# Stick-breaking attention: the scores of two heads made together, with their products in turn

### What is the reference?

```python
def stick_breaking_attention(q, k, v):
    s_len = q.shape[1]
    scale = 1.0 / math.sqrt(q.shape[-1])
    qf = q.astype(jnp.float32) * scale
    ...
    for start in range(0, s_len, Q_BLOCK):
        end = start + Q_BLOCK
        z = jnp.einsum("bqhd,bkhd->bhqk", qf[:, start:end], kf[:, :end])
        ...
        causal = s_idx < t_idx
        log_keep = jnp.where(causal, jax.nn.log_sigmoid(-z), 0.0)
        log_after = lax.cumsum(log_keep, axis=3, reverse=True) - log_keep
        a = jnp.where(causal, jnp.exp(jax.nn.log_sigmoid(z) + log_after), 0.0)
        outs.append(jnp.einsum("bhqk,bkhd->bqhd", a, vf[:, :end]))
    return jnp.concatenate(outs, axis=1).astype(q.dtype)

def hybrid_mixer(h, w_in, conv_w, conv_b, conv_ln_g, conv_ln_b, w_conv_out, w_att_out, w_o):
    b, s, _ = h.shape
    proj = h @ w_in
    glu_in, qkv, gates = jnp.split(proj, [2 * CONV_WIDTH, 2 * CONV_WIDTH + 3 * ATT_WIDTH], axis=-1)
    u_val, u_gate = jnp.split(glu_in, 2, axis=-1)
    u = u_val * jax.nn.sigmoid(u_gate)
    u = causal_depthwise_conv(u, conv_w, conv_b)
    u = jax.nn.silu(layernorm(u, conv_ln_g, conv_ln_b))
    y_conv = u @ w_conv_out
    qkv = qkv.reshape(b, s, 3, N_HEADS, HEAD_DIM)
    o = stick_breaking_attention(qkv[:, :, 0], qkv[:, :, 1], qkv[:, :, 2])
    y_att = o.reshape(b, s, ATT_WIDTH) @ w_att_out
    g_conv, g_att = jnp.split(gates, 2, axis=-1)
    merged = jax.nn.sigmoid(g_conv) * y_conv + jax.nn.sigmoid(g_att) * y_att
    return merged @ w_o
```

### Which lines change?

`score_pair` makes the scores of two heads in one step: first the mask products of both heads, then for each block of keys and each of the three half products the even head's matmul and right after it the odd head's. It is used for heads 2 and 3, 4 and 5, 6 and 7; heads 0 and 1 are made as before. The loop on each engine goes by pairs (a, b). On TensorE it was, for each head, suffix sums, `stick_out` of the head before, a gate tile, and the scores of the head after next; it is now, for a pair, suffix sums of a, gate, suffix sums of b, `stick_out(a)`, scores of the next pair, `stick_out(b)`, gate. The lists of ScalarE and VectorE are set in the matching order. The arithmetic, the buffers and the number of taps and products in the loop are the same.

```diff
--- before.py
+++ after.py
@@ -692,16 +692,23 @@
             prepare("gates", 0)
             gate_tile(0)
             soft(1)
-            for h in range(HEADS):
-                weight(h)
-                if h:
-                    head_out(h - 1, qk_hi, pv_done, o_hi)
-                prepare("gates", h + 1)
-                if h + 1 < HEADS:
-                    gate_tile(h + 1)
+            for a in range(0, HEADS, 2):
+                b, more = a + 1, a + 2 < HEADS
+                if a:
+                    soft(b)
+                weight(a)
+                prepare("gates", a + 1)
+                gate_tile(a + 1)
+                products(3)
+                weight(b)
+                head_out(a, qk_hi, pv_done, o_hi)
+                if more:
+                    soft(a + 2)
+                prepare("gates", b + 1)
+                if more:
+                    head_out(b, qk_hi, pv_done, o_hi)
+                    gate_tile(b + 1)
                     products(3)
-                if h + 2 < HEADS:
-                    soft(h + 2)
             head_out(HEADS - 1, qk_hi, pv_done, o_hi)
             products(4)
             gate_tile(KT)
@@ -1240,16 +1247,25 @@
             v_tiles("v1", v_hi, v_lo, V1_BANK)
             feed("gates", 0)
             taps(3)
-            for h in range(HEADS):
-                if h + 1 < HEADS:
-                    softplus(h + 1)
-                feed("gates", h + 1)
+            def weight_lo(h):
                 dve.wait_ge(a_hi_ready, h + 1)
                 if h:
                     dve.wait_ge(pv_done, h)
                 nc.vector.tensor_tensor(a_lo[:], sb_a[:], a_hi[:].bitcast(f32), ALU.subtract).then_inc(a_ready, 1)
-                if h:
-                    head_lo(h - 1, qk_hi, qk_lo, o_hi, o_ready)
+
+            for a in range(0, HEADS, 2):
+                b, more = a + 1, a + 2 < HEADS
+                softplus(b)
+                feed("gates", a + 1)
+                weight_lo(a)
+                taps(4)
+                weight_lo(b)
+                head_lo(a, qk_hi, qk_lo, o_hi, o_ready)
+                if more:
+                    softplus(a + 2)
+                feed("gates", b + 1)
+                if more:
+                    head_lo(b, qk_hi, qk_lo, o_hi, o_ready)
                 taps(4)
             head_lo(HEADS - 1, qk_hi, qk_lo, o_hi, o_ready)
             for i in range(KT + 1, 2 * KT):
@@ -1839,6 +1855,28 @@
                               (qk_hi[rows, n // 2, queries], qk_lo[rows, n // 2, queries]), False, True, **free)
                 ins.then_inc(z_done, 1)
 
+            def score_pair(a):
+
+                pair = (a, a + 1)
+                for n in pair:
+                    pe.wait_ge(a_exp, 3 * (n - 1))
+                    for kb in range(NB):
+                        c, at = KEY_BANK[kb]
+                        nc.tensor.matmul(ps[:, 3 * (n % 2) + c, at:at + P], ident_b[:], mask_kq[:], start=at == 0,
+                                         stop=False, **free)
+                for kb in range(NB):
+                    c, at = KEY_BANK[kb]
+                    w = SEQ - P * kb
+                    keys, queries = slice(P * kb, P * (kb + 1)), slice(P * kb, SEQ)
+                    for k_half, q_half in ((qk_hi, qk_hi), (qk_hi, qk_lo), (qk_lo, qk_hi)):
+                        for n in pair:
+                            rows = rows_of(n)
+                            ins = nc.tensor.matmul(ps[:, 3 * (n % 2) + c, at:at + w], k_half[rows, 4 + n // 2, keys],
+                                                   q_half[rows, n // 2, queries], start=False,
+                                                   stop=k_half is qk_lo, **free)
+                            if kb == NB - 1 and k_half is qk_lo:
+                                ins.then_inc(z_done, 1)
+
             def suffix_sums(n):
                 pe.wait_ge(sp_ready, n + 1)
                 for kb in range(NB):
@@ -1888,13 +1926,17 @@
             gate(0)
             pe.wait_ge(lo_of["v1"], 3)
             scores(1)
-            for n in range(HEADS):
-                suffix_sums(n)
-                if n:
-                    stick_out(n - 1)
-                gate(n + 1)
-                if n + 2 < HEADS:
-                    scores(n + 2)
+            for a in range(0, HEADS, 2):
+                b = a + 1
+                suffix_sums(a)
+                gate(a + 1)
+                suffix_sums(b)
+                stick_out(a)
+                if a + 2 < HEADS:
+                    score_pair(a + 2)
+                    stick_out(b)
+                    gate(b + 1)
+            gate(HEADS)
             stick_out(HEADS - 1)
             for i in range(KT + 1, 2 * KT):
                 gate(i)
```

### What did one profiled run look like?

The page is one execution under the profiler, slowest core; times in us unless marked ns, Lnnn a source line. Parts: engine busy times, 40 slices in busy tenths (PEclk is TensorE's granted clock), DMA queues, the critical chain, the costliest instruction groups (busy, mean ns, idle before and its releaser), DMA issues.

```text
span 1383.9 us, 19803 instructions
## 1 busy us (share of the span) xinstructions
PE 1352.0 (98%) x7788; PEld 1176.1 (85%) x7788; DVE 989.4 (71%) x1390; ACT 717.0 (52%) x1170; POOL 171.9 (12%) x155
## 2 busy tenths in 40 slices
PE   9999999999999999999999999999799999999997
PEld 7888888788769999998887788888678999998885
DVE  6799898687687788887337855767587878777332
ACT  4466886553465555572224544556465555565221
POOL 3388343200100000004000011110000000000000
PEclk9999999999999999999999999999999999999999
DMA  9422112455702323235432153520211322323221
GB/s 367 145 89 92 47 46 78 151 194 194 265 16 71 114 92 122 92 107 182 138 106 77 61 161 106 146 77 16 107 47 45 111 104 98 117 107 107 91 91 61
DMA packets 44542, 153.62 MB, mean 111 GB/s; under 512 B 5857, under 2 KB 6113, under 8 KB 44322
## 3 DMA queue, kind: packets, MB, share of 16 engines
q1 hardware_dynamic: 42882, 149.70, 31.6%
q0 software_dynamic: 1568, 2.65, 0.9%
HBM read 143.39 MB, written 2.10 MB: 105 GB/s over the span
## 4 chain that ended last, share of the span: by engine, by line
PE 89%; DVE 7%; ACT 3%; issue 1%; POOL 0%; DVEq 0%; ACTq 0%; POOLq 0%
PE ps L1701 27%; PE ps L1703 27%; PE ps L1702 27%; PE ps L1851 1%; DVE t_buf L1069 1%; PE ps L1789 1%; PE ps L2098 1%; DVE w_lo L1035 1%; PE ps L1743 1%; PE ps L1754 1%; PE ps L1755 1%; PE ps L1759 1%; DVE h_lo L1061 1%; ACT w_hi L557 0%; PE ps L2079 0%
## 5 line engine op out<-in xcount | busy, mean ns | idle before, releaser
L1701 PE MATMUL ps<-h_hi,w_hi 128*128 128x256 f32 (+1 forms) x1120 | 374.0, 334 | 3.0 <-ACT sq L785 1.1
L1703 PE MATMUL ps<-h_hi,w_lo 128*128 128x256 f32 (+1 forms) x1120 | 371.7, 332 | 0.0
L1702 PE MATMUL ps<-h_lo,w_hi 128*128 128x256 f32 (+1 forms) x1120 | 371.5, 332 | 0.0
L1035 DVE TENSOR_TENSOR w_lo<-raw,w_hi 128x1024 fp32r<-128x1024 f32 x141 | 183.9, 1308 | 116.4 <-ACT w_hi L557 115.7
L1701 PEld LDWEIGHTS ps<-h_hi,w_hi 128*128 128x128 f32 x1120 | 212.8, 190 | 26.8 <-issue 3.5
L1703 PEld LDWEIGHTS ps<-h_hi,w_lo 128*128 128x128 f32 x1120 | 212.8, 190 | 20.5
L1702 PEld LDWEIGHTS ps<-h_lo,w_hi 128*128 128x128 f32 x1120 | 212.9, 190 | 19.5 <-issue 0.5
L557 ACT ACTIVATE w_hi<-raw 128x1024 fp32r<-128x1024 f32 x141 | 148.4, 1056 | 147.0 <-PE ps L1703 76.1
L1025 DVE TENSOR_TENSOR w_lo<-quads,w_hi 128x1024 fp32r<-128x1024 f32 (+1 forms) x152 | 165.0, 1086 | 72.7 <-ACT w_hi L557 72.7
L557 ACT ACTIVATE w_hi<-quads 128x1024 fp32r<-128x1024 f32 (+1 forms) x152 | 144.6, 951 | 78.2 <-PE ps L1703 76.5
L1701 PE MATMUL ps<-act_hi,w_hi 128*128 128x512 f32 x352 | 137.0, 389 | 0.0
(11 more groups left out here) (308 smaller groups left out, 2274.4 us busy)
## 6 DMA issues: line engine op xcount, KB each, us to landing
quads<-in_ffn_in SPq DMA_DIRECT2D x76, 512.0 KB, 4.4
raw<-in_ffn_out SPq DMA_DIRECT2D x44, 512.0 KB, 3.7
raw<-in_ada SPq DMA_DIRECT2D x32, 512.0 KB, 4.1
raw<-in_qk SPq DMA_DIRECT2D x25, 512.0 KB, 3.6
ada<-in_ada SPq DMA_DIRECT2D x16, 512.0 KB, 7.9
raw<-in_gates SPq DMA_DIRECT2D x16, 512.0 KB, 3.6
raw<-in_v SPq DMA_DIRECT2D x12, 512.0 KB, 3.7
raw<-in_ffn_in SPq DMA_DIRECT2D x12, 512.0 KB, 4.1
```

The lines of the kernel that those rows point to most:

```text
L1035: nc.vector.tensor_tensor(w_lo[SLOT[p]][:], raw[q % RAW][:], w_hi[SLOT[p]][:].bitcast(f32), ALU.subtract).then_inc(raw_used, 1)
L1701: nc.tensor.matmul(out, w[0], v[0], start=start, stop=False, **kw)
L1702: nc.tensor.matmul(out, w[0], v[1], start=False, stop=False, **kw)
L1703: return nc.tensor.matmul(out, w[1], v[0], start=False, stop=stop, **kw)
```

### How long did it take before?

| | us |
|---|---|
| time, median of 3 runs | 1386.01 |
| lowest and highest run | 1385.12, 1388.52 |
| the profiled execution, its span | 1383.9 |
| TensorE matmul busy in it | 1352.0 (98%) |
| VectorE busy | 989.4 (71%) |
| ScalarE busy | 717.0 (52%) |
| GpSimd busy | 171.9 (12%) |
| from 150 to 240 us: TensorE, VectorE, ScalarE busy | 88.3, 86.7, 68.6 of 90 |

### What was expected?

TensorE and VectorE were taken as nearly full, with a closed chain of 28.3 us a pair (25.2 before) setting the pace. Its +7.2 us on 1386.0 led to a forecast of 1393.0 us, range 1387.5 to 1396.0.

### What happened to the run time?

Change in run time: +0.94%.

| | before | changed |
|---|---|---|
| time, median, us | 1387.26 (4 runs) | 1399.11 (4 runs) |
| lowest and highest, us | 1385.12, 1389.04 | 1398.92, 1402.04 |
| span of the profiled execution, us | 1383.9 | 1397.2 |
| TensorE matmul busy, us | 1352.0 | 1355.2 |
| granted clock over the span | 0.994 | 0.986 |

The ratio is 1.0094 with a 95% interval of 1.0082 to 1.0107: the change makes the kernel slower, by 12 to 13 us (the medians differ by 11.9, the traced executions by 13.3). That is the forecast direction, with a larger loss than the 7.2 us of the sum, and 3 us above the range.

A forecast was written before the change was run, and what follows sets the result against it.

The forecast's parts named there:

- the 7.2 us of the sum: In the attention heads, the last odd head's stick_out was to start at 243.6 us where it started at 236.4: +7.2 us.
- The chain: Across TensorE, ScalarE and VectorE in the attention heads, a closed loop of 28.3 us a pair, where a pair took 25.2.
- The overlap of the score products: On TensorE, two heads' 64-row products overlapping save at most 7 us, but off the chain, so the saving turns into waiting.
- Three turns of 28.3 us: From stick_out(1) at 158.7 us, three rounds of the closed chain were to bring stick_out(7) at 243.6 us.
- The way to the other side: ScalarE and VectorE run further ahead, the chain stays open, overlapped scores show in full: 1379 us; faster was given 0.10.

### Why was the prediction right in direction and too small?

**The main cause of the measured 12 to 13 us is the order, which closes a chain of dependencies through ScalarE and VectorE that is longer than TensorE's work for a pair.** The stretch from the first suffix sums to the merge (the stage) grew from 143.3 to 159.2 us, TensorE's waits in it from 1.7 to 14.9 us, all for VectorE. Moving ScalarE's softplus step of the odd head ahead of the gate copy, with no work changed, took the waits for the softplus halves away and brought the kernel from 1399.1 to 1392.5 us and the stage to 148.0 us. Part of that is that GpSimd's additions then met other instructions.

**The chain: right in its links.** The prediction said that stick_out of the odd head, the gate tile, gate copy and products, soft, softplus, a panel, the halving of the even head's weights, four taps, the halving of the odd head's weights and the even head's output make a loop of 28.3 us where a pair took 25.2. The changed kernel's trace lists these links one after the other in the first turn (from one odd head's stick_out to the next), and stick_out(1) starts 18.6 us after the first suffix sums (predicted 18.4).

**The overlap of the score products: right that it is worth nothing in this order.** Two heads' products take the 2.1 us that one head's took. The Trainium skill, in "TensorE: Matmul & The Clock Gate", under "Why this matters for your kernels", says that matmuls which contract over few rows run concurrently when their operands are slices of 32 rows that lie in distinct row groups; the trace agrees, here with two slices of 64. What TensorE saves it spends waiting: with the scores made one head after the other in the same order the stage took 159.15 us where the paired form took 159.2. With small matmuls of constants put into TensorE's waits, which change nothing else, and the same granted clock in both, it took 155.85 and 155.94.

**"Three turns of 28.3 us": this step failed.** The turns took 31.4, 28.5 and 33.6 us, together 8.6 us more than predicted. In the changed kernel's trace, link by link, in us (the prediction's terms add up to 28.2):

| | predicted | first turn | second | third |
|---|---|---|---|---|
| stick_out and gate tile | 7.4 | 10.3 | 7.4 | 7.4 |
| gate copy, products, soft | 6.5 | 6.5 | 6.5 | 7.1 |
| softplus and weight panel | 5.1 | 5.1 | 5.1 | 7.4 |
| halving of the even head's weights | 1.5 | 2.5 | 2.5 | 2.5 |
| four taps | 5.3 | 4.7 | 4.7 | |
| halving of the odd head's weights, even head's output, hand-overs | 2.4 | 2.2 | 2.2 | |
| the last two rows together | 7.7 | 6.9 | 6.9 | 9.3 |

1. *TensorE's clock, taken as full throughout: 2.8 us of the first turn and 1.6 of the third.* Every row of the kernel before showed 1.00 in this stretch, in which TensorE was idle only once, for 1.7 us near its end. The change makes waits, and behind the first, 2.95 us long, stick_out and the first quarter of the gate tile ran at 0.50 (1.2 GHz): 10.3 us (158.51 to 168.78) where they took 7.4. The third turn ends through TensorE itself: stick_out(6) and the gate tile behind it took 9.2 us (242.83 to 252.01) where 7.5 is usual, and stick_out(7) waited for nothing else. With small matmuls in the waits ahead of the odd heads' suffix sums and stick_out, the first two turns took 28.6 us each, the third still 33.1, and the stage was 3.3 us shorter. In the time this gain couldn't be told from none (1399.0 where the changed kernel took 1399.1, ratios 1.0085 and 1.0094), so it is shown for the stage of one trace, not for the median. "TensorE: Matmul & The Clock Gate" of the Trainium skill, under "Part 1: The HAM clock gate", gives 1.2 GHz for an idle array and 2.4 GHz for a busy one; both levels appear here.

2. *VectorE's durations, taken over from another order: about 1.0 us in each turn and 1.1 more in the third, for which the taps gave back 0.6 in each of the first two.* The prediction took 1.48 us for each halving of weights. In the new order GpSimd's additions of the convolution run beside the even head's halving (in the first two turns they start 0.5 us ahead of it): three of the eight took 2.56 to 2.58 us, and in the last turn a weight panel took 2.30 where 1.22 is usual, all on the chain. The 5.3 us for four taps, on the other hand, had been read beside GpSimd's additions; here the taps took 4.7. That the second turn came within 0.2 us of the predicted 28.3 is therefore in part luck: a halving too short and taps too long. With nine of GpSimd's additions cut to 8 columns, beside the small matmuls in the waits, the halvings and the panel fell back to 1.49 and 1.22 us and the taps to 2.7, the turns from 28.6, 28.6 and 33.1 to 27.0, 27.5 and 29.7 us, and the time from 1399.0 to 1392.9 us. The Trainium skill states the mechanism in "SBUF — State Buffer", under "Who interferes with whom": a VectorE instruction with two SBUF inputs contends with a GpSimd instruction that reads SBUF. The halving of weights is one of those, and the trace agrees.

3. *Left out of the sum: 1.15 us in the third turn* for a VectorE product for the modulation vector, which stood in the loop of the kernel before as well (1.2 us at 231.76), *and 0.5 us* in which softplus waited for the taps ahead of it, which took 5.9 us in that turn, and not for ScalarE.

The 7.2 us predicted and the 8.6 us of the turns make 15.8 against the measured 15.9 of the stage. What follows the merge took 2.2 us less in the traced execution; the part is the same program, and in the eight traces it took 1098.0 to 1100.8 us.

**The way to the other side, that the chain wouldn't close and the overlap would show in full (1379 us): didn't occur.** Even with the odd head's soft step moved early and small matmuls ahead of the odd head's stick_out, the kernel took 1389.1 us, 0.19% above the kernel before. Whether the overlap is worth something once that step is early, no run shows.

### What carries over to other kernels?

When an order is changed for the sake of one engine, follow each loop of dependencies through the in-order lists of all engines and compare its length with the work of the busiest engine for one turn; what is saved on an engine inside a loop that is longer than its work turns into waiting. Durations and the clock read from a trace belong to its order: where new waits arise on TensorE, price what stands behind them at half clock as a case of its own, and where an order moves, look which engine's instructions will newly run side by side and which no longer will. Check a sum link by link even where its total fits, as errors in two links can cancel. A step that frees the next engine should stand ahead of copies that nobody waits for: here this one move was worth half of the loss.

### What did the runs show of the hardware that I had not expected?

- A VectorE subtraction of two SBUF operands of 128 by 1280 took 1.48 us alone and 2.58 us beside a GpSimd addition; one that began 0.56 us ahead of the addition (149.13, addition from 149.69) took 1.48. Four taps of 128 by 512 took 2.7 us beside additions of 8 columns and 4.7 to 5.9 us beside additions of 512. GpSimd's additions took 1.29 to 2.54 us in the changed kernel.
- The same length of wait didn't always bring the clock down. In the changed kernel it was 1.00 in the stretch behind 2.27 us of waiting that ended at 179.44; behind an equal wait that ended at 207.96 it stayed at 1.00 to 208.88 and was 0.51 from there to 212.33. With the scores made one head after the other, two kernels are the same program up to the second pair, and their waits ahead of stick_out(1) are 0.75 and 0.77 us: in one TensorE ran at about half clock behind it (0.52 from 160.60 to 164.00), in the other at 1.00.
